# Half of the output projection inside attention, the mask added by TensorE, and expert steps of 128, 96 and 64 tokens in numbers 2, 12 and 18

### What does this kernel compute?

```python
proj = h @ w_in[i]
y_ssd = ssd_mixer(...)                 # [512, 512]
# y_att: for each block of 128 queries and each of 4 heads
    s = jnp.einsum('bqhjd,bkhjd->bhjqk', q[:, q0:q1], k[:, :q1]) * scale
    s = jnp.where(kpos <= qpos, s, -jnp.inf)
    a = jax.nn.softmax(s, axis=-1)
    w = a[:, :, 0] - lam * a[:, :, 1]
    outs.append(jnp.einsum('bhqk,bkhe->bqhe', w, v[:, :q1]))
x = x + jnp.concatenate([y_ssd, y_att], axis=-1) @ w_out[i]      # 1024 x 1024
x = x + moe_ffn(rms_norm(x, g_ffn[i]), w_router[i], b_router[i], w_up[i], b_up[i], w_down[i], b_down[i])
gate = jax.nn.sigmoid(rms_norm(x, g_ple[i]) @ w_ple_gate[i])
x = x + (p[i] @ w_ple_proj[i]) * gate
return rms_norm(x, g_final)
```

### Which lines change?

The half of the projection that multiplies the SSD rows (k 0 to 3) runs for tiles 1 to 3 inside attention, one k for each unit, into PSUM banks 6 and 7, and VectorE adds it to the residual there; tile 0's half runs around the last attend. Attention keeps to banks 4 and 5 for the rest. The weights of the projection come by rows and not by columns, in matmuls of 512 columns. The mask is a bfloat16 matmul with an identity into the scores. The first five pairs of expert steps are laid out as 96, 128, 64, 128, 64 tokens in their even step, and all others as 96; the odd step is 64 as before. The ranks of the experts in the first pairs are set to match.

```diff
-    PEELED = 4
+    PEELED = 5
-    FIRST_OF_PAIR = [MIDDLE] + [LARGE] * (PEELED - 1) + [MIDDLE] * (PAIRS - PEELED)
+    FIRST_OF_PAIR = [MIDDLE, LARGE, SMALL, LARGE, SMALL] + [MIDDLE] * (PAIRS - PEELED)
+    SMALL_PAIRS = FIRST_OF_PAIR.count(SMALL)
+    PEELED_RANKS = [0, 1, PAIRS - SMALL_PAIRS, 2, PAIRS - SMALL_PAIRS + 1]
...
             for c in range(4):
-                load_dense(OUT_SLOT + c, w_out_v, WCOL * c)
+                sp.dma_start(ring[:, OUT_SLOT + c, :].rearrange("p (f n) -> p f n", f=2),
+                             w_out_v[:, 2 * c:2 * c + 2, :]).then_inc(slot_loaded[OUT_SLOT + c], 16)
...
             def score(u):
...
-                    mm(ps[:, (u % 2) * 2 + j, 0:nk], qkT[half, h, b * P:(b + 1) * P], qkT[half, AH + h, 0:nk],
-                       start=True, stop=True).then_inc(scored, 1)
+                    s = ps[:, (u % 2) * 2 + j, :]
+                    mm(s[:, 0:nk], qkT[half, h, b * P:(b + 1) * P], qkT[half, AH + h, 0:nk], start=True, stop=False, skip_group_check=True)
+                    mm(s[:, b * P:nk], ident_b[:], attmask[:], start=False, stop=True, skip_group_check=True).then_inc(scored, 1)
 
             def turn_w(u):
                 b = u // AH
                 pe.wait_ge(weighed, u + 1)
-                if u >= 2:
-                    pe.wait_ge(w_copied, u - 1)
+                if u >= 1:
+                    pe.wait_ge(w_copied, u)
...
+            def mix_products(j, ks, banks, first):
+                for k in ks:
+                    for h in range(2):
+                        last = mm(ps[:, banks[h], :], hT[:, k, j * P:(j + 1) * P],
+                                  ring[:, OUT_SLOT + k // 2, (k % 2) * D + h * BANK:(k % 2) * D + (h + 1) * BANK],
+                                  start=(k == first), stop=(k == KD - 1), skip_group_check=True)
+                return last
+
+            def mix_ssd(j, k):
+                if j == 1 and k == 0:
+                    for c in range(XT // 2):
+                        pe.wait_ge(slot_loaded[OUT_SLOT + c], 16)
+                    pe.wait_ge(mix_copied, NT)
+                elif k == 0:
+                    pe.wait_ge(half_added, (j - 1) % NT)
+                last = mix_products(j, (k,), (6, 7), 0)
+                if k == XT - 1 and j:
+                    last.then_inc(half_mixed, 1)
 
             score(0)
             score(1)
             for u in range(UNITS):
                 if u + 2 < UNITS:
                     score(u + 2)
-                turn_w(u)
                 if u:
                     attend(u - 1)
+                if 1 <= u <= (NT - 1) * XT:
+                    mix_ssd((u - 1) // XT + 1, (u - 1) % XT)
+                turn_w(u)
+            for k in range(2):
+                mix_ssd(0, k)
             attend(UNITS - 1)
...
+            for k in range(2, XT):
+                mix_ssd(0, k)
+            for c in range(XT // 2, 4):
                 pe.wait_ge(slot_loaded[OUT_SLOT + c], 16)
-
             pe.wait_ge(expd, 2 * UNITS)
-            project_mix(0, range(XT))
             turn_o(0)
             turn_o(1)
             for j in range(NT):
                 pe.wait_ge(mix_copied, NT + j + 1)
-                if j >= 2:
-                    pe.wait_ge(mixed_added, j - 1)
-                last = project_mix(j, range(XT if j == 0 else 0, KD))
+                if j == 0:
+                    last = mix_products(j, range(XT, KD), (6, 7), 0)
+                else:
+                    if j == NT - 1:
+                        pe.wait_ge(mixed_added, j - 1)
+                    last = mix_products(j, range(XT, KD), (2 * (j % 2), 2 * (j % 2) + 1), XT)
                 last.then_inc(mixed, 1)
...
                 for j in range(2):
                     dve.wait_ge(scored, 2 * u + j + 1)
                     s = ps[:, (u % 2) * 2 + j, :]
-                    link(v.tensor_tensor(s[:, b * P:nk], s[:, b * P:nk], attmask[:], ALU.add))
                     v.tensor_reduce(out=att_s[:, u % 2, j:j + 1], in_=s[:, 0:nk], axis=AX, op=ALU.max,
                                     negate=True).then_inc(maxed, 1)
...
                 if u % AH == 0 and u:
                     keep_o(u // AH - 1)
+                    dve.wait_ge(half_mixed, u // AH)
+                    xj = xres[:, u // AH, :].rearrange("p (a n) -> p a n", a=2)
+                    v.tensor_tensor(xj, ps[:, 6:8, :], xj, ALU.add).then_inc(half_added, 1)
```

More of the change, by code:

```diff
@@ L27 @@
 MASKED = -1e30
-N_CONSTS = 19
+N_CONSTS = 25
 N_PARAMS = 8
@@ L147, in hybrid_ssd_diffattn_moe_ple_kernel @@
         ones = sb("ones", [P, P])
-        attmask = sb("attmask", [P, P])
+        attmask = sb("attmask", [P, P], BF16)
+        ident_b = sb("ident_b", [P, P], BF16)
         iota = sb("iota", [P, P])
@@ L302, in hybrid_ssd_diffattn_moe_ple_kernel @@
         bias_rows_loaded = sem("bias_rows_loaded")
-        slot_loaded = [sem(f"slot_loaded{s}") for s in range(SLOTS)]
+        slot_loaded = {s: sem(f"slot_loaded{s}") for s in (0, 1, 2, 3, 8, 9, 10, 11)}
         up_loaded = [sem(f"up_loaded{k}") for k in range(UP_CHUNKS)]
@@ L364, in hybrid_ssd_diffattn_moe_ple_kernel @@
         mixed = sem("mixed")
+        half_mixed = sem("half_mixed")
+        half_added = sem("half_added")
         mixed_added = sem("mixed_added")
@@ L440, in groups_of, with after_second @@
             return FIRST_OF_PAIR[i // 2] if i % 2 == 0 else SMALL
+        def after_second(i):
+            return 16 * sum(len(groups_of(q)) > 1 for q in range(i + 1)) if isinstance(i, int) else i * 8 + 16 * (1 - SMALL_PAIRS)
         def is_static(i, least):
@@ L570, in _ @@
             sp.dma_start(gple, g_ple.to_broadcast([P, D])).then_inc(gain_loaded, 16)
-            sp.wait_ge(scattered[1], n * 8)
+            sp.wait_ge(scattered[1], after_second(n - 2))
             sp.dma_start(gfin, g_final.rearrange("(a n) -> a n", a=1).to_broadcast([P, D])).then_inc(tail_loaded, 16)
@@ L601, in _ @@
             link(nc.gpsimd.memset(ones[:], 1.0))
+            link(nc.gpsimd.tensor_copy(ident_b[:], ident[:]))
             link(nc.gpsimd.affine_select(out=upper[:], in_=ones[:], compare_op=ALU.is_ge, fill=0.0,
@@ L618, in _ @@
             link(nc.gpsimd.tensor_copy(slot_of[:, 2, :], iota_i))
-            link(nc.gpsimd.iota(iota_i[:, 0:2 * E], pattern=[[0, 2], [1, PAIRS], [PAIRS, 2]], base=0, channel_multiplier=0))
+            link(nc.gpsimd.iota(iota_i[:, 0:2 * E], pattern=[[0, 2], [1, PAIRS], [PAIRS + SMALL_PAIRS, 2]], base=-SMALL_PAIRS, channel_multiplier=0))
             link(nc.gpsimd.tensor_copy(step_rank[:], iota_i[:, 0:2 * E]))
+            halves = step_rank[:].rearrange("p (a c) -> p a c", a=2)
+            for q, rank in enumerate(PEELED_RANKS):
+                link(nc.gpsimd.memset(halves[:, :, 2 * q:2 * q + 1], float(rank)))
             link(nc.gpsimd.iota(token_i[:], pattern=[[P, NT]], base=0, channel_multiplier=1))
@@ L673, in _ @@
             pool.wait_ge(gathered[0], (n + 1) * 16)
-            pool.wait_ge(gathered[1], (n + 2) * 8)
+            pool.wait_ge(gathered[1], after_second(n))
             pool.wait_ge(scattered[0], n * 16)
-            pool.wait_ge(scattered[1], n * 8)
+            pool.wait_ge(scattered[1], after_second(n - 2))
         @block.scalar
@@ L820, in copy_w @@
                     act.wait_ge(attended, u - 1)
-                nc.scalar.activation(wgtT[:, u % 2, 0:nk], ps[:, 4 + u % 2, 0:nk], ACT.Copy).then_inc(w_copied, 1)
+                nc.scalar.activation(wgtT[:, u % 2, 0:nk], ps[:, 4, 0:nk], ACT.Copy).then_inc(w_copied, 1)
             def square_o(b):
@@ L832, in copy_o @@
                 act.wait_ge(mix_turned, NT + b + 1)
-                nc.scalar.activation(hT[:, XT:KD, b * P:(b + 1) * P], ps[:, 6 + b % 2, :].rearrange("p (k t) -> p k t", k=AH),
+                nc.scalar.activation(hT[:, XT:KD, b * P:(b + 1) * P], ps[:, 5 - b % 2, :].rearrange("p (k t) -> p k t", k=AH),
                                      ACT.Copy).then_inc(mix_copied, 1)
@@ L891, in copy_y @@
                 if len(groups) > 1 and (not isinstance(i, int) or i >= 2):
-                    act.wait_ge(scattered[1], i * 8)
+                    act.wait_ge(scattered[1], after_second(i - 2))
                 nc.scalar.activation(yg[:, 0:w], ps[:, 4:6, :].rearrange("p a n -> p (a n)")[:, 0:w], ACT.Copy).then_inc(y_ready, 1)
@@ L1122, in turn_w @@
                 pe.wait_ge(weighed, u + 1)
-                if u >= 2:
-                    pe.wait_ge(w_copied, u - 1)
+                if u >= 1:
+                    pe.wait_ge(w_copied, u)
                 for k in range(b + 1):
-                    last = nc.tensor.transpose(ps[:, 4 + u % 2, k * P:(k + 1) * P], wgt[:, u % 2, k * P:(k + 1) * P], ident[:])
+                    last = nc.tensor.transpose(ps[:, 4, k * P:(k + 1) * P], wgt[:, u % 2, k * P:(k + 1) * P], ident[:])
                 last.then_inc(w_turned, 1)
@@ L1132, in attend @@
                 if h == 0:
-                    if b < 2:
+                    if b < 1:
```

(40 more changed lines are left out.)

### What did one profiled run look like?

One profiled execution on the slowest core, in us unless ns is written; L12 is line 12 of the kernel. 1 busy time (PEld: TensorE's weight loads), 2 busy tenths in 40 slices (PEclk: granted clock), 3 DMA queues, 4 the chain that ended last, 5 costly groups with the idle time before them and its releaser, 6 DMA issues.

```text
span 1455.6 us, 20172 instructions
## 1 busy us (share of the span) xinstructions
PE 1351.8 (93%) x7574; PEld 606.9 (42%) x7574; DVE 485.4 (33%) x1178; ACT 263.4 (18%) x419; POOL 105.5 (7%) x121
## 2 busy tenths in 40 slices
PE   4999986996999999999999999999999999999777
PEld 3877863883333333332333323322232332223255
DVE  6736668356742111111221112211121121112374
ACT  4242445230100010000100001000010000001334
POOL 1000000000000010100011000100000010000000
PEclk9999988997999999999999999999999999999979
DMA  7412341215999999999999999999999999998931
GB/s 204 147 54 87 116 156 36 62 63 211 389 354 412 369 412 369 413 415 418 417 419 416 416 418 418 418 417 416 416 416 418 418 417 415 415 417 360 368 116 58
DMA packets 107065, 461.22 MB, mean 317 GB/s; under 512 B 18212, under 2 KB 31156, under 8 KB 73648
## 3 DMA queue, kind: packets, MB, share of 16 engines
q1 hardware_dynamic: 99904, 443.33, 76.4%
q0 software_dynamic: 6976, 16.80, 3.0%
q10 hardware_dynamic: 144, 0.52, 0.1%
HBM read 450.90 MB, written 15.07 MB: 320 GB/s over the span
## 4 chain that ended last, share of the span: by engine, by line
PE 75%; DMA 15%; DVE 7%; ACT 2%; issue 1%; POOL 0%; SPq 0%; POOLq 0%; ACTq 0%; DVEq 0%
PE ps L1258 53%; DMA ring<-in_w_up_dram 13%; PE ps L1019 7%; PE ps L1166 4%; PE ps L1371 3%; PE ps L1236 2%; DMA y_rows<-zs,scatter_idx 1%; DVE att_s L1614 1%; DVE xres L1926 1%; DVE in_lo L1432 1%; PE ps L1075 1%; PE ps L986 1%; DMA ring<-y_rows 1%; ACT in_hi L714 1%; PE ps L1139 1%
## 5 line engine op out<-in xcount | busy, mean ns | idle before, releaser
L1258 PE MATMUL ps<-ring,qkT 128*64 128x512 f32 (+1 forms) x3072 | 603.6, 598 | 16.7 <-DMA ring<-in_w_up_dram 16.5
L1258 PEld LDWEIGHTS ps<-ring,qkT 128*64 128x64 f32 (+1 forms) x3072 | 171.3, 129 | 408.2 <-issue 364.9
L1258 PE MATMUL ps<-ring,xbcT 128*64 128x512 f32 (+1 forms) x1952 | 306.3, 507 | 0.0
L1715 DVE TENSOR_SCALAR qkT<-ps 128x512 f32<-128x512 f32 (+2 forms) x32 | 27.2, 849 | 507.8 <-PE ps L1258 507.8
L1258 PEld LDWEIGHTS ps<-ring,xbcT 128*64 128x64 f32 (+1 forms) x1952 | 95.1, 125 | 188.8 <-issue 176.7
L652 POOL DMA_INDIRECT y_rows<-zs,scatter_idx x48 | 48.6, 1013 | 872.7 <-DVE gather_idx L1679 429.5
L879 ACT ACTIVATE qkT<-ps 128x512 f32<-128x512 f32 (+2 forms) x33 | 24.0, 726 | 349.8 <-PE ps L1236 349.8
L1670 DVE TENSOR_REDUCE slot_tok<-ps 128x2 f32<-128x4 f32 (+1 forms) x34 | 5.4, 160 | 230.1 <-PE ps L1230 230.1
L642 POOL DMA_INDIRECT zs<-hn_rows,gather_idx x50 | 52.0, 1039 | 383.7 <-issue 349.8
L884 ACT ACTIVATE xbcT<-ps 128x512 f32<-128x512 f32 (+2 forms) x32 | 23.2, 724 | 309.6 <-PE ps L1236 309.6
L893 ACT ACTIVATE zs<-ps 128x512 f32<-128x512 f32 (+2 forms) x32 | 23.2, 724 | 277.5 <-PE ps L1258 269.4
(11 more groups left out here) (326 smaller groups left out, 1194.3 us busy)
## 6 DMA issues: line engine op xcount, KB each, us to landing
ring<-in_w_up_dram SPq DMA_DIRECT2D x256, 1024.0 KB, 18.4
ring<-in_w_down_dram SPq DMA_DIRECT2D x128, 1024.0 KB, 22.0
ring<-in_w_in_dram SPq DMA_DIRECT2D x12, 1024.0 KB, 10.7
ring<-y_rows SPq DMA_DIRECT2D x4, 2048.0 KB, 7.8
ring<-in_w_out_dram SPq DMA_DIRECT2D x4, 1024.0 KB, 12.4
ring<-in_w_ple_gate_dram SPq DMA_DIRECT2D x4, 1024.0 KB, 12.6
xres<-in_x_dram SPq DMA_DIRECT2D x4, 512.0 KB, 6.8
hn_rows<-work SPq DMA_DIRECT2D x4, 512.0 KB, 2.7
```

The source lines that it names most:

```text
L1258: last = mm(ps[p * g.rows:(p + 1) * g.rows, bank, 0:n], stationary, moving[:, p * n:(p + 1) * n], start=start, stop=stop, skip_group_check ...
L1715: v.tensor_scalar(gate, ps[:, 0:banks, 0:BANK:2], SWIGLU_LIMIT, None, ALU.min).then_inc(gate_clamped, 1)
```

### What were the times without the change?

| what | value |
|---|---|
| median of 3 runs | 1456.24 us (1455.19 to 1457.48) |
| profiled execution, its own time | 1457.37 us |
| its span | 1455.6 us |
| mean granted TensorE clock | 0.971 |
| busy: PE, DVE, ACT, POOL | 93%, 33%, 18%, 7% |
| chain that ended last | PE 75%, DMA 15%, DVE 7%, ACT 2% |
| HBM read, written | 450.90 MB, 15.07 MB |

### Did it help?

Run time stayed within half a per cent, up by 0.35%.

The change made the kernel slower: 1461.6 us (median of 7 runs, 1460.15 to 1463.82) against 1455.94 us before (7 runs, 1455.19 to 1457.69), a ratio of 1.0035 with a 95% interval of 1.0025 to 1.0046. The forecast was 1441 us, faster. The profiled execution has a span of 1459.2 us and a mean granted clock of 0.971.

What follows compares the result with a forecast made beforehand. Attention waits in turns on VectorE's chain, the projection is bound by TensorE, the expert steps end on weight traffic. 20.7 + 2 - 9 - 3 - 2 = about 9 us; 1456.2 - 9 - 6 = 1441 us, range 1430 to 1452.

Steps and rivals of the forecast that it cites:

- the moved half: Half the projection of tiles 1 to 3, run inside attention: 20.7 us leave the stretch behind; net gain about 9 us.
- The expert steps: Expert stage: missing traffic 4.4 us in each of two large pairs, 1.5 in the third; first stays, about 6 us go.
- Attention: Attention stage: moved work lands in 16 us of idle TensorE time; dependencies keep some idle, so attention grows about 9 us.
- The mask: Attention scores: 32 small TensorE matmuls replace VectorE additions of 0.29 us and more each, off the path; no cost given.
- The wait for w_out: First moved product in attention: first two pieces of w_out come late for unit 1, costing about 3 us.
- The clock: Attention: the mean granted clock, 0.74 before, was expected to rise with the load.
- That it might stay low: Strongest way to slower: clock stays 0.74, moved work costs 28 us plus 7 of waits, expert order nothing; 1468 us; slower 0.07.
- Behind attention: Projection behind attention: norms of tiles 1 to 3 hide less well behind halves of 6.9 us, costing 2 us more.
- Tile 0's half: Projection around the last attend: about 2 us of this half slip ahead of the last attend, counted as gain.

### Why was the forecast wrong?

**The main cause.** Moving half of the projection cost more than it gave. With the new expert steps alone the kernel took 1448.98 us, with the moved half added to them (and the mask on VectorE) 1457.57 us: the moved half lost 8.6 us and used up the whole gain of the expert steps. The mask on TensorE added 4.0 us to that, 1461.60 us (4.8 us by the ratios to the kernel before as timed beside each). Three costs at the side were each taken out alone, and they are more than the kernel lost: without the work on the expert biases between the norms the kernel took 8.4 us less than the change, with each unit's two scores kept side by side 5.7 us less, and with the weights of the projection loaded earlier 4.7 us less (8.9, 6.0 and 4.7 us by the ratios). I had 2, 0 and 3 us for them. Together they are 18.8 us and would leave 1442.8 us, about the 1441 us of the forecast; that is an estimate, since no kernel had all three.

**The expert steps: the mechanism was right, one term was too small.** I said that 128-token steps keep weight slots occupied, that the traffic missing in the first of them stays missing and that 6 us of the rest come back. With the new layout as the only edit the kernel took 8.3 us less (1448.98 against 1457.31 us), and in the changed kernel the experts' stretch was 8.7 us shorter. The first large pair did not stay as it was: it moved 406 GB/s in place of 390, so that 1.8 us of traffic were missing there and not 4.4. Why it did is open.

**Attention: the growth was mis-sized, 23.8 us in place of 12.** I had the moved half (20.7 us, and some of tile 0's) fill 16 us in which TensorE was idle, so that attention would grow by about 9 us, and 3 more for a wait. It grew by 23.8 us, almost all of the 24.1 us of work that went in. Idle time in the stage fell from 16.0 to 6.7 us, while TensorE's busy time rose from 37.6 to 70.8 us, 9 us more than was moved. Most of the miss is not the filling of idle time. With the two scores of a unit kept side by side attention grew by 15.3 us, 6.5 of them idle for the projection's weights (w_out), and the 8.8 us that are left are what I had forecast for the moved half. That is read from one trace, but it points to the mask and the wait as the terms that failed in this stage.

**The mask: a term put at nothing, and a step that failed.** I counted VectorE's additions (at 0.29 us, where most in the chain of waits before take 0.22) and took the 32 small matmuls as free. Each stood between the two scores of a unit, which had run side by side on halves of the rows (512 columns: 1.13 us for both), and made them run one after the other (1.12 us each). With the same mask matmuls behind both scores, the last attend ended 8.5 us earlier and the kernel took 1455.92 us, 5.7 us less than the change. The mask's own matmuls were cheap: in that order the mask on TensorE beat the mask on VectorE by 4.2 us at the last attend.

**The wait for w_out: right in kind, too small.** I expected 3 us. TensorE sat idle for 4.7 us, and with w_out loaded ahead of two other pieces the kernel took 1456.95 us, 4.7 us less.

**The clock: it rose, as forecast, but late.** It was at 0.50 from 206 to 222 us in the changed kernel and at full from 224 us on, in all 0.89 over attention where it had been 0.75. That it might stay low, which I had held against the forecast, did not happen in the change, but it did in another mix of work: with the mask on TensorE and nothing moved, it stayed at 0.50 from 208 to 272 us, and that kernel took 1466.68 us, 17.7 us more than with the new expert steps alone.

**Behind attention: 2 us for the norms was far too little, the step that failed by most.** I said that the norms of tiles 1 to 3 hide less well behind halved products and put that at 2 us. From the last attend to the router's second half the change took 52.1 us where 64.85 - 24.1 = 40.8 us had been possible, 11.3 us more than that. TensorE idled 2.1 us and 5.7 us for norms and 2.8 us while the last block's output was normalised. Tile 0's half had covered that last wait before, so moving 3.44 us of it ahead of the last attend, which I counted as 2 us won, gave little; this is read from the trace and was not tried. The norms themselves were fast enough. Between them stood work on the expert biases, two subtractions of 3.3 us on VectorE and three copies of 2.76 us on ScalarE, that products of 13.82 us for each tile had hidden and products of 6.87 us did not. Without them (the table then held only rounded biases) the kernel took 1453.19 us, 8.4 us less, and TensorE had no wait between the products and the router. The router also ran partly at half clock after the waits, 5.46 us for its second part where it had taken 3.68 us.

What stays open: the repairs were not tried together, nor with the mask on VectorE, so how the 8.6 us that the moved half cost divide is not measured. The trace of that kernel shows TensorE idle 5.7 us for w_out, 2.8 us for the last block's output and 2.1 and 4.1 us for norms. What the single bank for the turned weights, the new order of the units and VectorE's three additions of 1.23 us cost was not tried. Why the clock rose in the kernels with moved products and in the one with only the mask did not was not isolated.

### What carries over to other kernels?

When work is moved into the idle time of an engine, ask what it used to hide where it stood: a side task between two norms is free under a product of 13.8 us and not under one of 6.9. Ask too whether its data are there by then. A small matmul is not priced by its own columns when it comes between two that share the array. Put it behind both.

### What was not expected of the hardware?

TensorE can be recorded busy without a gap for over 60 us and keep the clock of 1.2 GHz. With the mask on TensorE and nothing moved it did so from 208 to 272 us, at 0.50, with scores of 64 rows, masks, transposes and attends of 128 columns. The kernel before, with the same stage and almost a third of it idle, had 2.4 GHz from 228 to 250 us. The kernels with moved products of 128 rows and 512 columns among the rest had it from between 216 and 224 us and kept it while those of tiles 1 to 3 ran; with the mask on VectorE it fell to 0.50 at about 265 us, after the last of those for tile 3 (until 260.01 us), and stayed there until about 275 us. The Trainium skill (TensorE: Matmul & The Clock Gate, What's actually happening) says that "the default state is throttled, and activity releases the throttle". Read with TensorE recorded busy throughout, that would have the clock rise in the first of these kernels; the measurement decides, and it stayed at 0.50.
